# Modulation rows in one 256-wide product a tile, turned by two products instead of one

### What is the reference?

```
silu_c, silu_cc = silu(c), silu(c_ctx)                 # 1024 each
for l in range(2):
    mod_l = silu_c  @ w_mod[l] + b_mod[l]              # w_mod[l]: 1024 x 6144
    mod_c = silu_cc @ w_mod[l] + b_mod[l]
    sh1, sc1, g1, sh2, sc2, g2 = split(mod_l, 6)       # and the same of mod_c
    h = rms_norm(x, norm1[l]) * (1 + sc1) + sh1
    ... four token mixers (one recurrent, three attentions), merged through gates
    x = x + g1 * out
    f = rms_norm(x, norm2[l]) * (1 + sc2) + sh2
    x = x + g2 * (swiglu(f) if l == 0 else top-2-of-8 expert swiglu(f))
return rms_norm(x, final_norm)
```

### What was edited?

The row product does one product of 256 columns a row tile, where it did two of 128; row tile `k` goes to group `k % 4`, where the groups were told apart by `k % 2` and the column half. Each group therefore holds a part of the sum for all 256 columns. ScalarE copies 256 columns to `ROWS`, which it did with 128. The turn is two products with a two-column `sel`, one for each column half; it was one product with a four-column `sel`. The `ROWS` tile, the banks, the order of the units and all semaphores stay.

```diff
--- before.py
+++ after.py
@@ -61,7 +61,7 @@
 
 CN = {}
 _n = 0
-for _name, _w in (("ones", 128), ("sel", 4), ("ident", 128), ("heads", 128), ("rot64", 128), ("rot96", 128), ("tri", 128),
+for _name, _w in (("ones", 128), ("sel", 2), ("ident", 128), ("heads", 128), ("rot64", 128), ("rot96", 128), ("tri", 128),
                   ("cos64", 256), ("sin64", 256), ("cos96", 256), ("sin96", 256), ("band", 512),
                   ("strict0", 128), ("strict1", 128), ("incl0", 128), ("incl1", 128),
                   ("near0", 64), ("near1", 64), ("far0", 64), ("far1", 64), ("eye64", 64), ("iota", 256), ("lane8", 8)):
@@ -517,17 +517,18 @@
                 pe.wait_ge(unit_loaded[u % RING], 16 * (u // RING + 1))
                 w = ring[:, u % RING, :]
                 for k in range(KD):
-                    for c in range(2):
-                        g = 2 * (k % 2) + c
-                        at = k * UC + c * P
-                        ins = mm(bank[b][32 * g:32 * g + 32, 0:P], csil[:, k, :], w[:, at:at + P], k < 2, k >= KD - 2)
+                    g = k % 4
+                    ins = mm(bank[b][32 * g:32 * g + 32, 0:UC], csil[:, k, :], w[:, k * UC:(k + 1) * UC],
+                             k < 4, k >= 4)
                 ins.then_inc(*tick(unit_used, "mod row product", l, m))
 
             def mod_turn(l, m, half, b):
 
                 pe.wait_ge(*done("mod row", l, m))
-                mm(bank[b][:, UC:UC + 4], T(ROWS)[:, half * P:(half + 1) * P], C("sel", 4))\
-                    .then_inc(*tick(products, "mod product", l, m))
+                for c in range(2):
+                    at = (half * 2 + c) * P
+                    ins = mm(bank[b][:, UC + 2 * c:UC + 2 * c + 2], T(ROWS)[:, at:at + P], C("sel", 2))
+                ins.then_inc(*tick(products, "mod product", l, m))
 
             def first_modulation():
                 pe.wait_ge(*done("csil rest"))
@@ -1450,7 +1451,7 @@
             def mod_row(l, m, half, b):
 
                 act.wait_ge(*done("mod row product", l, m))
-                f(T(ROWS)[:, half * P:(half + 1) * P], bank[b][:, 0:P], ACT.Copy).then_inc(*tick(scalars, "mod row", l, m))
+                f(T(ROWS)[:, half * UC:(half + 1) * UC], bank[b][:, 0:UC], ACT.Copy).then_inc(*tick(scalars, "mod row", l, m))
 
             def mod_bias(l, m, b):
 
@@ -2784,8 +2785,7 @@
     put("band", np.concatenate([band[:P], band[P:]], 1))
     put("iota", np.tile(np.arange(256.0), (P, 1)))
     put("lane8", np.tile(np.arange(8.0), (P, 1)))
-    place = np.arange(4)[None, :]
-    put("sel", ((row % 32 == place % 2) & (row // 32 % 2 == place // 2)) * 1.0)
+    put("sel", (row % 32 == np.arange(2)[None, :]) * 1.0)
     return cn
```

### What did one profiled run look like?

One profiled execution on the slowest core, in us unless ns is written; L12 is line 12 of the kernel. 1 busy time (PEld: TensorE's weight loads), 2 busy tenths in 40 slices (PEclk: granted clock), 3 DMA queues, 4 the chain that ended last, 5 costly groups with the idle time before them and its releaser, 6 DMA issues.

```text
span 2863.8 us, 49678 instructions
## 1 busy us (share of the span) xinstructions
PE 2752.0 (96%) x19396; PEld 2276.5 (79%) x19396; DVE 1922.9 (67%) x2524; ACT 1524.5 (53%) x2045; POOL 0.2 (0%) x4
## 2 busy tenths in 40 slices
PE   7999999998999999899989989999999999999997
PEld 5787777886888888678768988888888888888886
DVE  3766574336322333576646669898898989889897
ACT  5534473223322222553436447777777777777775
POOL 0000000000000000000000000000000000000000
PEclk8999999999999999999999989999999999999998
DMA  6011372223222222101144448999999998999995
GB/s 269 2 47 38 111 266 102 90 103 111 89 89 103 89 102 96 66 2 47 45 148 177 179 175 323 354 350 355 352 363 355 359 355 338 366 352 360 358 357 199
DMA packets 79842, 575.81 MB, mean 201 GB/s; under 512 B 8896, under 2 KB 10176, under 8 KB 10176
## 3 DMA queue, kind: packets, MB, share of 16 engines
q1 hardware_dynamic: 78960, 568.49, 52.4%
q10 hardware_dynamic: 720, 4.99, 0.5%
HBM read 572.39 MB, written 1.05 MB: 200 GB/s over the span
## 4 chain that ended last, share of the span: by engine, by line
PE 90%; DVE 6%; ACT 3%; issue 1%; DMA 0%; DVEq 0%; SPq 0%; ACTq 0%
PE bank L481 88%; ACT arena L1383 1%; PE bank L1291 1%; PE bank L1103 1%; DVE arena L2247 1%; DVE weights_low L1937 0%; DMA xT<-xin 0%; ACT weights_high L1383 0%; PE bank L888 0%; DVE arena L1913 0%; ACT hT L1383 0%; DVE arena L2153 0%; ACT modT L1383 0%; ACT L1383 0%; DVE arena L2033 0%
## 5 line engine op out<-in xcount | busy, mean ns | idle before, releaser
L1383 ACT ACTIVATE arena<-bank 128x512 f32<-128x512 f32 (+5 forms) x581 | 255.6, 455 | 777.9 <-PE bank L481 696.5
L1383 ACT ACTIVATE weights_high<-ring 128x1024 fp32r<-128x1024 f32 (+1 forms) x366 | 508.6, 1397 | 292.5 <-PE bank L481 292.2
L1937 DVE TENSOR_TENSOR weights_low<-ring,weights_high 128x1024 fp32r<-128x1024 f32 x220 | 266.7, 1224 | 404.8 <-ACT weights_high L1383 404.6
L2457 DVE TENSOR_TENSOR weights_low<-ring,weights_high 128x2048 fp32r<-128x2048 f32 x146 | 334.5, 2291 | 70.6 <-ACT weights_high L1383 69.1
L481 PE MATMUL bank<-h_low,weights_high 128*128 128x512 f32 (+1 forms) x960 | 348.8, 363 | 0.0
L481 PE MATMUL bank<-arena 64*64 64x64 f32 (+6 forms) x5168 | 302.6, 247 | 22.7 <-DVE arena L2153 5.8
L481 PEld LDWEIGHTS bank<-arena 64*64 64x64 f32 (+3 forms) x5168 | 252.9, 146 | 48.7 <-issue 18.3
L481 PE MATMUL bank<-weights_high,tokens_high 128*128 128x512 f32 x684 | 271.9, 397 | 1.6 <-DVEq L2480 1.6
L481 PE MATMUL bank<-weights_high,tokens_low 128*128 128x512 f32 x684 | 267.2, 391 | 0.0
L2457 DVE TENSOR_TENSOR more_weights_low<-arena,weights_high 128x2048 fp32r<-128x2048 f32 x108 | 247.4, 2291 | 24.8 <-ACT weights_high L1383 24.6
L1383 ACT ACTIVATE weights_high<-arena 128x2048 fp32r<-128x2048 f32 x108 | 207.1, 1918 | 47.4 <-PE bank L481 47.4
(11 more groups left out here) (292 smaller groups left out, 5356.3 us busy)
## 6 DMA issues: line engine op xcount, KB each, us to landing
ring<-wstream SPq DMA_DIRECT2D x377, 1024.0 KB, 4.8
arena<-wstream SPq DMA_DIRECT2D x162, 1024.0 KB, 4.8
sm<-small ACTq DMA_DIRECT2D x2, 1568.0 KB, 8.3
xT<-xin SPq DMA_DIRECT2D x1, 2048.0 KB, 9.4
cn<-consts ACTq DMA_DIRECT2D x1, 1636.0 KB, 6.9
out<-hT SPq DMA_DIRECT2D x2, 512.0 KB, 3.0
vec<-vecs SPq DMA_DIRECT2D x1, 121.5 KB, 2.6
cn<-consts ACTq DMA_DIRECT2D x1, 66.0 KB, 2.7
```

The source lines that it names most:

```text
L1383: return nc.scalar.activation(o, i, func, **kw)
L1937: step(vx.tensor_tensor(ring_low[:, u % RING, cols], ring[:, u % RING, cols], wh[:, j % 4, :].bitcast(F32), ALU.subtract), "weights low", j)
L2457: return vx.tensor_tensor(low, raw, moe_high(q).bitcast(F32), ALU.subtract)
```

### How fast was the old version?

| | us |
|---|---|
| median of 3 runs | 2865.6 (2860.59 to 2865.97) |
| the profiled execution | 2865.6 |
| span of its profile | 2863.8 |
| TensorE matmul busy | 2752.0 (96%) |
| VectorE busy | 1922.9 (67%) |
| ScalarE busy | 1524.5 (53%) |
| matmuls on `csil`, busy, 1536 instructions | 56.0 |
| chain that ended last: share of TensorE | 90% |

### Faster or slower?

Change in run time: +0.53%.

The kernel after takes 2877.46 us (median of 7 runs, 2869.84 to 2886.19), the kernel before 2865.6 us in the runs beside it (2859.88 to 2868.72). These two medians differ by 11.9 us. The ratio over all runs on record, 29 of the kernel after, is 1.0053, 95% interval 1.004 to 1.0067: slower by about 15 us. The number lies in the forecast range, but "within 0.2%" was forecast as the likeliest outcome, and that did not come.

A forecast was written before the change was run, and what follows sets the result against it. Only added time on TensorE's path, not hidden behind ScalarE, heads or transfers, was to count: 1.2 us in layer 0, 1.8 and 0.5 in layer 1, 0.3 in the opening, about +3.8 us (0.13%). Expected 2869 us, range 2863 to 2878.

The forecast's parts named there:

- within 0.2%: Whole kernel: the time after the change stays within 0.2% of before; chance 0.62.
- the opening: Eight modulation units stream in, mostly waiting for transfers; only the bare last unit pays, 0.3 us.
- the row product: TensorE, each unit: half as many matmuls, twice as wide, same columns; 0 to 0.1 us more than 1.08 us.
- the prices of copy and turn: Each unit: ScalarE's copy from 0.27 to 0.384 us, +0.11 us; TensorE's turn about 0.2 us more.
- that ScalarE hides the longer turn in layer 0: Layer 0 attention: the 0.2 us longer turn ends before the modulation's bias starts, within the row product's 0.33 us wait.
- the attention stage of layer 0: Only the row product's 0 to 0.1 us is left in 24 units, about 1.2 us.
- The copy did hide: Layer 0 attention: the copy's added 0.11 us hides behind heads and turns.
- The last unit: End of the opening: the last unit's copy and turn are bare, 0.3 us.
- attention of layer 1: About six units with copy and turn bare pay 0.3 us each, 1.8 us; the other ten about 0.5 us together.
- way to slower: Hiding fails: all forty attention units pay 0.35 us each, 14 us, giving 2880 us; slower had chance 0.32.

### Why was the prediction wrong?

The kernel after is 0.53% slower (0.40 to 0.67%), about 15 us, where under 4 us were forecast. The main cause is the second turn product: with nothing changed in the kernel before but that this product was issued twice, it took 2877.72 us against 2862.02 (ratio 1.0046), while the wide copy alone took 2861.43 (ratio 0.9996), and the wide row product alone left every stretch up to the experts within 0.7 us of before. About half of the 15 us, or somewhat more, is the product's own time on TensorE's path; most of the rest goes with a lower granted clock, and how that comes about is not shown. In the kernel with that product issued twice it is the same: about 7 us on the path (1.3 in the opening, 3.4 and some 2 in the attention stages), and the rest with a lower clock, in part in other stretches than after the change.

**Right: the row product.** The forecast gave it 0 to 0.1 us more, as it passes the same number of columns in four groups. It takes 1.07 us for 1.08, with 16 instructions for 32.

**Right: the prices of copy and turn.** The copy was put at 0.11 us more and takes 0.38 to 0.41 us for 0.27 to 0.31. The turn was put at 0.2 us more and takes 0.50 for 0.28 (0.61 for 0.39 after an idle spell). The Trainium skill, "TensorE: Matmul & The Clock Gate", section "LDWEIGHTS (loading the stationary operand)", gives the time of a weight load in nanoseconds as its columns divided by 1.2, whatever the contraction dimension: an estimate by it for two more loads of 128 columns is 213 ns. The traces agree: the second product adds two weight loads, and with two columns streamed the turn is 0.22 us longer.

**Wrong: that ScalarE hides the longer turn in layer 0.** This is the step that failed. The forecast read "LDWEIGHTS ... [0.33 <-ACT modT]" as TensorE standing still for the bias, and let the 0.2 us vanish in it. The row of the matmul itself, right below it, shows no idle, and in the rows it was read from the bias had ended at 401.26 us (400.84 + 0.42), 0.23 before that weight load. The weight loads of the scores were through, but their matmuls still ran: in the step before, they ended at 397.83 us, and the row product started at 397.79. In the kernel after the bias is done 0.25 us ahead of the row product, and the weight load's idle is still 0.33 us. In 16 of the 24 steps there was next to no slack to hide in, so the turn's 0.22 us went into the step nearly whole: 4.18 to 4.37 us, and 3.37 to 3.59. Only in six steps, where the matmul itself had been idle for 0.29 us, as in this row of the timeline before, was it absorbed; they took 4.17 us before and 4.16 after, and no idle stands in the row after (the last two of the 24 had 0.08 us of idle and went from 3.53 to 3.59):

```profile
356.41 1.08 PE L481 MATMUL bank<-ring,csil 128*32 128x128 f32 x32 [0.29 <-ACT modT L1383]
```

```profile
363.74 1.07 PE L481 MATMUL bank<-ring,csil 128*32 128x256 f32 x16
```

For the attention stage of layer 0 the forecast had 1.2 us, from the row product, and none from the turn. It is 3.4 us (97.80 to 101.20), nearly all from the turn: 101.22 us with the turn alone doubled, 97.99 with the wide copy alone. The copy did hide, as forecast, but for the first two steps, which have no heads to hide behind.

**Mis-sized: the opening.** It was taken to wait mostly for transfers, with 0.3 us for the last unit. But four units were already in the ring, and there TensorE went from a row product to the turn of the unit before and on to the next row product without a pause. Timeline of before, then of after:

```profile
22.72 1.08 PE L481 MATMUL bank<-ring,csil 128*32 128x128 f32 x32
24.05 1.08 PE L481 MATMUL bank<-ring,csil 128*32 128x128 f32 x32
25.38 1.08 PE L481 MATMUL bank<-ring,csil 128*32 128x128 f32 x32
```

```profile
22.57 1.07 PE L481 MATMUL bank<-ring,csil 128*32 128x256 f32 x16
24.11 1.07 PE L481 MATMUL bank<-ring,csil 128*32 128x256 f32 x16
25.64 1.07 PE L481 MATMUL bank<-ring,csil 128*32 128x256 f32 x16
```

Each takes 1.53 us for 1.33; with the wide copy alone it stays 1.33. From the second row product to the first projection matmul it is 23.0 us for 21.6, 1.4 us more, and 1.3 us more with the turn alone doubled. The last unit, for which 0.3 us had been put down, cost nothing: from its row product to that matmul it is 8.06 us in both kernels.

**Missing: the granted clock.** The forecast had no term for it. In the scans of layer 0, which follow the opening and hold no changed line, TensorE was at 2.4 GHz before but for the first 4.6 and 3.5 us, and after it fell to 1.2 GHz again at 156.2 us for 3.4 us and at 238.1 for 13.7: 0.92 for 1.00 between 150 and 250 us, in both of two profiles of each. These stretches took 5.5 and 6.0 us more. In the 10.1 us before the second fall TensorE was busy for 9.29, with no pause longer than 0.49. Doubling the turn in the opening alone brings a fall there too (300.22 and 300.38 us for 296.82 and 296.29), and lifts the whole time by 4.5 us by the medians, of which the opening itself explains some 1.3. So the link to the second turn product in the opening is shown; whether it is the longer opening or the added work in it, and how the clock comes to fall more than a hundred microseconds later, is not. A test with the opening delayed by ScalarE instead of TensorE was not run.

**Partly open: attention of layer 1.** 2.3 us were forecast, and 6.5 and 8.0 us came (75.49 to 81.98, 75.69 to 83.67). At full clock the last seven steps are 0.22 us longer each (4.24 to 4.46), and a step with bare copy and turn 0.33 (4.31 to 4.64); a dozen such steps make about 3 us, near the forecast. The 2.21 us of idle that the forecast had put down to the copy were mostly ScalarE's other work ahead of it: the copy itself took 0.27. The rest goes with a lower granted clock, 0.93 before and 0.90 after in the stage, 0.88 in the second profile, that is 10.4 us at 1.2 GHz before (10.2 in its second profile), and 17.1 and 20.5 after. The two profiles after show the price: 3.4 us more at 1.2 GHz, and 1.69 us more time. At that rate, an estimate, about 3 us are left as direct cost in both. The same estimate, from the mean of both profiles before, gives 2.1 us for the turn doubled alone (76.05 us, 7.0 of them at 1.2 GHz) and 0.7 for the wide copy alone (76.28 us, 10.2), in sum 2.8. Why all three together bring the stage so much more time at 1.2 GHz stays open.

**The sum.** By the means of the two profiles of each kernel: opening 1.7, scans 5.7, attention of layer 0 3.4, attention of layer 1 7.2, the rest -0.9, in all 17.2 us. Directly the change makes some 7 to 8 us of it (1.4, 3.4 and about 3, of which some 0.7 is the bare copies in layer 1), and the lower clock the rest, an estimate. Single runs at the same mean clock put the direct part somewhat higher: at 0.983 four runs after took 2869.84 to 2873.17 us and nine before 2860.99 to 2863.76, about 9 us apart, and at 0.980 seven and seven lie about 12 apart. So the split is not sharp, but the lower clock is not the whole of it. The forecast's way to slower, "if all forty attention units paid the turn and the copy in full ... 2880 us", came near in size, but by luck: the copy stayed hidden in most of layer 0, six steps absorbed the turn, and the clock made up the sum.

### What carries over to other kernels?

Idle of the weight loads is no slack of TensorE: look at the idle of the matmul's own row, and whether the matmuls ahead of it end before it starts. A product with two output columns is not cheap when its stationary operand is 128 columns wide; here it was 0.22 us each, against nothing gained by halving the instructions of the row product. And when an early stage gets longer, compare the granted clock of the later, unchanged stages too: here the scans gave 5.7 us of 17. When one part of a change, tried alone, matches the whole time, compare the stages as well: here the doubled turn matched it, with some of its time in another stretch.

### What did the runs show of the hardware?

Eight float32 products of 256 columns in place of sixteen of 128, in the same four column groups of 32, take the same time, 1.07 us for 1.08: halving the instructions at the same number of columns gained 0.01 us. A stage can lose clock without a change of its own: the scans between 150 and 250 us ran at a granted clock of 1.00 in both profiles before, 0.92 in both after, and 0.95 in both with the turn doubled in the opening alone, so repeatably that chance is no explanation. Over the single runs of one kernel the time moves with the mean clock: the kernel after took 2869.84 us at 0.983 and 2884.17 at 0.978.
